# Pooling states gathered on chip, and attention scores of two heads side by side in three PSUM banks

**Trace summary.** One profiled execution on the slowest core, in us unless ns is written; L12 is line 12 of the kernel. 1 busy time (PEld: TensorE's weight loads), 2 busy tenths in 40 slices (PEclk: granted clock), 3 DMA queues, 4 the chain that ended last, 5 costly groups with the idle time before them and its releaser, 6 DMA issues.

```text
span 1090.4 us, 17126 instructions; the slowest of 8 cores (1083.7 to 1090.4 us)
## 1 busy us (share of the span) xinstructions
PE 1045.7 (96%) x6867; PEld 983.8 (90%) x6867; DVE 575.9 (53%) x1211; ACT 445.1 (41%) x824; POOL 0.2 (0%) x4
## 2 busy tenths in 40 slices
PE   6998999999989999999999999999999888899996
PEld 5997788899989999999999999998998667889895
DVE  5336554375953343434343333358857257876765
ACT  4414633232643514142423233335624346554551
POOL 0000000000000000000000000000000000000000
PEclk9999999999989999999999999999999989899998
DMA  8603122143313332423232422113136837776730
GB/s 236 213 1 122 39 68 83 41 115 117 117 39 97 97 116 78 116 78 116 78 116 64 130 60 77 41 58 116 59 116 167 247 121 236 236 238 223 259 124 26
DMA packets 41826, 127.59 MB, mean 117 GB/s; under 512 B 8964, under 2 KB 12948, under 8 KB 40980
## 3 DMA queue, kind: packets, MB, share of 16 engines
q1 hardware_dynamic: 41172, 118.02, 34.4%
q10 hardware_dynamic: 576, 8.48, 2.6%
HBM read 122.93 MB, written 12.03 MB: 124 GB/s over the span
## 4 chain that ended last, share of the span: by engine, by line
PE 89%; DMA 4%; DVE 4%; ACT 1%; issue 1%; SPq 0%; DVEq 0%; ACTq 0%
PE PS L1731 61%; PE PS L1747 8%; PE PS L1765 5%; PE PS L2159 4%; PE PS L2153 3%; DMA WR<-in_w 2%; DMA Z<-in_x 1%; PE PS L2042 1%; DMA TH<-in_th 1%; PE PS L1832 1%; PE PS L1879 1%; PE PS L1854 1%; PE PS L2103 1%; DVE WSA L1099 1%; PE PS L1826 1%
## 5 line engine op out<-in xcount | busy, mean ns | idle before, releaser
L1731 PE MATMUL PS<-XS,WSB 128*128 128x324 f32 x1824 | 276.0, 312 | 1.6 <-issue 0.9
L1731 PEld LDWEIGHTS PS<-XS,WSB 128*128 128x128 f32 x1824 | 272.2, 188 | 3.1 <-issue 2.1
L1731 PE MATMUL PS<-XS,WSA 128*128 128x324 f32 (+4 forms) x1392 | 243.4, 333 | 12.2 <-DVE XS L1118 9.6
L1731 PEld LDWEIGHTS PS<-XS,WSA 128*128 128x128 f32 x1392 | 225.5, 191 | 25.4 <-issue 13.2
L1731 PE MATMUL PS<-HID,WSA 128*128 128x324 f32 x1152 | 173.2, 310 | 1.7 <-DVE Z L1269 1.7
L1731 PEld LDWEIGHTS PS<-HID,WSA 128*128 128x128 f32 x1152 | 170.6, 188 | 2.4 <-DVE Z L1269 2.4
L1269 DVE TENSOR_TENSOR Z<-Z,PS 128x324 f32<-128x324 f32 x144 | 70.1, 492 | 120.5 <-PE PS L1731 95.4
L1099 DVE TENSOR_TENSOR WSA<-WR,WSA 128x1024 fp32r<-128x1024 f32 x95 | 115.9, 1222 | 28.6 <-ACT WSA L684 28.5
L684 ACT ACTIVATE WSA<-WR 128x1024 fp32r<-128x1024 f32 x94 | 97.5, 1048 | 80.2 <-PE PS L1731 45.0
L869 ACT ACTIVATE RT<-PS 128x324 f32<-128x324 f32 x64 | 28.1, 440 | 223.8 <-PE PS L1731 223.8
L1352 DVE TENSOR_TENSOR HID<-ST,HID 128x324 fp32r<-128x324 f32 x64 | 31.8, 496 | 143.4 <-ACT HID L878 143.4
(11 more groups left out here) (282 smaller groups left out, 1034.5 us busy)
## 6 DMA issues: line engine op xcount, KB each, us to landing
WR<-in_w SPq DMA_DIRECT2D x179, 512.0 KB, 4.3
out_d_ks<-in_cache_d_k ACTq DMA_DIRECT2D x8, 510.0 KB, 4.1
out_d_vs<-in_cache_d_v ACTq DMA_DIRECT2D x8, 510.0 KB, 5.5
TH<-in_th SPq DMA_DIRECT2D x10, 320.0 KB, 5.6
TBD<-in_tbd SPq DMA_DIRECT2D x3, 1024.0 KB, 10.1
TBS<-in_tbs SPq DMA_DIRECT2D x8, 320.0 KB, 3.4
KCD<-in_kc SPq DMA_DIRECT2D x4, 640.0 KB, 5.7
VCD<-in_vc SPq DMA_DIRECT2D x5, 512.0 KB, 9.1
```

Of the source, the lines that this page charges most:

```text
L1731: last = pe.matmul(unit_bank(key)[:, 0:w], ws(t)[:, a, o:o + P], src[:, b_, k, c0:c0 + w], start=(k == 0 and n == 0), stop=(k == nk - 1 an ...
```

**Timings so far.**

| | value |
|---|---|
| time, median of 3 | 1095.62 us (1094.47 to 1099.39) |
| the profiled execution's own time | 1092.19 us |
| span of its slowest core | 1090.4 us |
| spans of the 8 cores | 1083.7 to 1090.4 us |
| mean granted TensorE clock of the cores | 0.985 to 0.991 |
| TensorE busy | 1045.7 us (96%) |
| VectorE busy | 575.9 us (53%) |
| ScalarE busy | 445.1 us (41%) |
| chain of waits through TensorE | 89% of the span |
| DMA packets, under 512 bytes | 41826, 8964 |

**Reference program.**

```python
def odd_mixer(x, pos, hist, w_in, b_in, w_group, scale, w_out, b_out):
    proj = x @ w_in + b_in
    u, q, k, v = jnp.split(proj, [C_WIDTH, C_WIDTH + D_QKV, C_WIDTH + 2 * D_QKV], axis=-1)
    ...
        parts = [banded_window_attn(q, k, v, d, w // d, slopes) for w, d in D_BRANCHES]
        u_hist = jnp.zeros((Bn, POOL_MAX - 1, C_WIDTH), u.dtype)
    ...
    y_d = combine_branches(parts).reshape(Bn, T, D_QKV).astype(x.dtype)
    u_all = jnp.concatenate([u_hist, u], axis=1)
    pooled = multi_pool_minus_identity(u_all, T, pos).astype(x.dtype)
    y_c = jnp.einsum('btgc,gcd->btgd', pooled.reshape(Bn, T, C_GROUPS, C_GROUP_WIDTH), w_group)
    y_c = y_c.reshape(Bn, T, C_WIDTH) * scale
    mix = jnp.concatenate([y_c, y_d], axis=-1) @ w_out + b_out
    return mix, (u_all[:, -(POOL_MAX - 1):], new_k, new_v)
```

**Patch.** The pooling states are copied on ScalarE into two small tiles, CPO and CSO, and stored by two transfers in place of eight. Single-head score jobs are issued in pairs: the two heads, one on rows 0 to 63 and one on rows 64 to 127, write columns 0 to 1,279 of banks 0 to 2, in four matmuls whose order keeps the two heads out of the shared bank at the same time. Transposes move to banks 3 and 4, values to bank 5, and the products of the mixers keep banks 6 and 7. The four pooled products are spread over slots 5 to 8, and the load of BS stands ahead of the fifth load of TH.

```diff
-SLOT_SV, SLOT_OUT, SLOT_GW, SLOT_MIX = 12, 14, 9, 11
+SLOT_SV, SLOT_OUT, SLOT_MIX = 12, 14, 11
+
+GW_AT = {5: 0, 6: 1, 7: 2, 8: 3}
 
 O1_EARLY = 3
...
         units += [(("v1", j, g), T_OIN + 12 + j, "a") for j, g, k0, nk in V1_AT[i] if k0 + nk == KC]
-        units += [(("gw", c), T_GW, "v") for c in range(4) if i == SLOT_GW]
+        units += [(("gw", GW_AT[i]), T_GW, "v")] if i in GW_AT else []
     units += [(("o1", m), T_O1 + m, "v") for m in range(8)]
     for b in range(N_HB):
...
+def bank_of(u):
+
+    key = UNITS[u][0]
+    if key[0] in ("h", "gc", "gb"):
+        return 6 + u % 2
+    if key[0] == "v1":
+        return 7 if key[1:] in ((0, 1), (1, 1)) else 6
+    if key[0] == "gw":
+        return 7
+    if key[0] == "o1":
+        return (6, 7, 0)[key[1] % 3]
+    return 5 + u % 3
+
+
+BANK, BANK_BEFORE = [], []
+_held = {}
+for _u in range(len(UNITS)):
+    _b = bank_of(_u)
+    BANK.append(_b)
+    BANK_BEFORE.append(_held.get(_b))
+    _held[_b] = _u
 
...
+        CPO = at("CPO", [P, 4, 16], t + 23072)
+        CSO = at("CSO", [P, 4, POOL_HIST], t + 23328)
         KCD = at("KCD", [P, 4, NB_D * P], o_z)
...
         PSF = PS[:, :, :].rearrange("p a f -> p (a f)")
+        TURN = PSF[:, 3 * 512:5 * 512]
+        TURN_B = TURN.rearrange("p (b f) -> p b f", f=P)
+
+        def single_scores(second):
+
+            o = 1536 - NK if second else 0
+            return PSF[:, o:o + NK]
 
         def sem(name):
...
                 weight(t)
+            sp.wait_ge(states_out, 1)
+            sp.dma_start(io["c_p"].rearrange("p c k i -> p c (k i)"), CPO[:, :, :]).then_inc(stored_c, 16)
+            sp.dma_start(io["c_ps"][:, :, :], CSO[:, :, :]).then_inc(stored_b, 16)
             weight(T_GW)
             th_load(2)
             old_values(0)
             th_load(3)
             old_values(1)
             sp.wait_ge(pooled_done, 4)
-            for c in range(4):
-                sp.dma_start(io["c_p"][:, c, :, :], U[:, c, C_D + 384:C_S].rearrange("p (k i) -> p k i", k=4)[:, :, 28:32])\
-                  .then_inc(stored_c, 16)
-                sp.dma_start(io["c_ps"][:, c, :], US[:, c, NS:]).then_inc(stored_b, 16)
+            sp.dma_start(BS[:, :], io["bs"][:, :]).then_inc(bs_in, 16)
             th_load(4)
             old_values(2)
-            sp.wait_ge(stored_c, 16 * 4)
-            sp.dma_start(BS[:, :], io["bs"][:, :]).then_inc(bs_in, 16)
             old_values(3)
             th_load(5)
...
             for t in range(T_OIN + 8, T_OIN + 12):
                 w_high(t)
             act.wait_ge(kn_mm, 1)
             act.activation(KN1[:, :], PS[0:NS, 4, :], ACT.Copy).then_inc(kn_evac, 1)
+            result_taken(act, ("u1", 3, 1))
+            for c in range(4):
+                act.activation(CPO[:, c, :].rearrange("p (k i) -> p k i", k=4),
...
                     dve.wait_ge(pta_mm, n - 1)
-                dve.wait_ge(sa_mm, n + 1)
+                dve.wait_ge(sa_mm, n + 2 if 8 <= n < 16 and n % 2 == 0 else n + 1)
                 for i, (head, o) in enumerate(heads):
-                    ins = dve.tensor_tensor_reduce(out=SMA[0:r, s, o:o + w], in0=PSF[0:r, o:o + w], in1=table_a(n, head)[0:r, :],
+                    src = single_scores(n % 2) if 8 <= n < 16 else PSF[0:r, o:o + w]
+                    ins = dve.tensor_tensor_reduce(out=SMA[0:r, s, o:o + w], in0=src, in1=table_a(n, head)[0:r, :],
...
             def d_bias(n):
                 k = JOBS_D.index(n)
-                dve.wait_ge(sd_mm, k + 1)
+                dve.wait_ge(sd_mm, k + 2 if n in FIRST_D else k + 1)
                 if n in ("s1", "s2"):
...
                     dve.wait_ge(ptd_mm, TURNS.index(n - 2) + 1)
-                dve.tensor_tensor_reduce(out=SM1[:, s, :], in0=PSF[:, 0:NK], in1=TH[:, s, :], scale=1.0, scalar=-NEG,
+                dve.tensor_tensor_reduce(out=SM1[:, s, :], in0=single_scores(n in SECOND_D), in1=TH[:, s, :], scale=1.0, scalar=-NEG,
...
                     d_norm(JOBS_D[i - 1])
-                if i in (SLOT_GW, SLOT_GW + 1):
-                    for c in (0,) if i == SLOT_GW else (2, 3):
-                        pooled_out(c)
+                if i - 1 in GW_AT:
+                    pooled_out(GW_AT[i - 1])
...
 
-                u = AT[key]
-                if u >= 3:
-                    by, n = TAKEN[u - 3]
+                u = BANK_BEFORE[AT[key]]
+                if u is not None:
+                    by, n = TAKEN[u]
                     pe.wait_ge(taken_v if by == "v" else taken_a, n)
+                if key == ("o1", 2):
+
+                    pe.wait_ge(sd_min, len(JOBS_D))
...
 
+            pairs = [0]
+
+            def pair_scores(queries, keys, done):
+
+                for k0, k1, half in ((512, NK, 0), (P, NK, 1), (0, 512, 0), (0, P, 1)):
+                    if (k0, half) == (0, 1):
+                        pe.wait_ge(part_mm, pairs[0])
+                    last = pe.matmul(single_scores(half)[:, k0:k1], queries[half], keys[half][:, k0:k1], start=True, stop=True)
+                    if (k0, half) == (512, 0):
+                        pairs[0] += 1
+                        last.then_inc(part_mm, 1)
+                    if k0 == 0:
+                        last.then_inc(done, 1)
+
             def a_scores(n):
                 heads, w = job_a(n)
+                if 8 <= n < 16 and n % 2:
+                    return
                 if n:
                     pe.wait_ge(sa_min, n)
                 else:
...
                             k0 = C_D + (b_ - 1) * P
                             last = pe.matmul(PSF[:, o:o + 256], q, KTA[r, k0:k0 + 256], start=True, stop=True)
                 elif n < 16:
-                    half, c = divmod(head_a(n), 4)
-                    r = slice(half * HD, half * HD + HD)
-                    k0 = C_S - P
-                    for o, kw in ((0, 512), (512, P)):
-                        last = pe.matmul(PSF[:, o:o + kw], Y[r, c, C_S:C_E], KTA[r, k0 + o:k0 + o + kw], start=True, stop=True)
+                    pair_scores([Y[half * HD:half * HD + HD, (n - 8) // 2, C_S:C_E] for half in range(2)],
+                                [KTA[half * HD:half * HD + HD, C_S - P:C_S - P + NK] for half in range(2)], sa_mm)
+                    return
                 else:
                     pe.wait_ge(sample_a_in, 48)
...
             def d_scores(n):
                 k = JOBS_D.index(n)
+                if n in SECOND_D:
+                    return
                 if k:
                     pe.wait_ge(sd_min, k)
                 else:
                     result_taken(pe, ("q1", 3))
+                if n in FIRST_D:
+                    c = heads_d(n)[0] // 2
+                    pair_scores([YQ[half * HD:half * HD + HD, 4 + c, NS:NS + P] for half in range(2)],
+                                [K1T[half * HD:half * HD + HD, c, C_D:C_D + NK] for half in range(2)], sd_mm)
+                    return
                 if n in ("s1", "s2"):
                     pe.wait_ge(kc_in, 16 * 4)
                     pe.wait_ge(qbd_ready, 1)
...
             for i in range(N_SLOTS):
-                if i != SLOT_GW + 1:
-                    v1_part(i)
+                v1_part(i)
                 for n in TURNS_AT[i]:
                     d_turn(n)
                 for n in VALUES_AT[i]:
                     d_values(n)
-                if i == SLOT_GW + 1:
-
-                    v1_part(i)
-                if i == SLOT_GW:
-
-                    ready(T_GW)
-                    pe.wait_ge(po_lo, 1)
-                    for c in range(3):
-                        packed(("gw", c), [(T_GW, c * P)], PQ[:, c:c + 1, :])
                 if i < len(JOBS_D):
                     d_scores(JOBS_D[i])
+                if i in GW_AT:
+                    if GW_AT[i] == 0:
+
+                        ready(T_GW)
+                        pe.wait_ge(po_lo, 1)
+                    c = GW_AT[i]
+                    packed(("gw", c), [(T_GW, c * P)], PQ[:, c:c + 1, :])
                 if i in V1_TURNED_IN:
                     v1_turn(V1_TURNED_IN.index(i))
                 if i == SLOT_OUT:
                     d_turn("out")
-                if i == SLOT_GW:
-                    packed(("gw", 3), [(T_GW, 3 * P)], PQ[:, 3:4, :])
                 if i >= N_SLOTS - O1_EARLY:
                     o1_pooled(i - N_SLOTS + O1_EARLY)
 
```

More of the change, by code:

```diff
@@ L441, in unit_bank @@
         def unit_bank(key):
-            return PS[:, 5 + AT[key] % 3, :]
+            return PS[:, BANK[AT[key]], :]
         def ws(t):
@@ L666, in _ @@
             sp.wait_ge(stored_a, 16 * 4)
-            sp.wait_ge(stored_b, 16 * 9)
+            sp.wait_ge(stored_b, 16 * 6)
+            sp.wait_ge(stored_c, 16)
             sp.wait_ge(stored_d, 16 * 5)
@@ L738, in a_turned @@
                     act.wait_ge(oa_mm, values_before(n))
-                src = PS[:, 2:4, :].rearrange("p a (b f) -> p (a b) f", f=P)
+                src = TURN_B
                 if n < 16:
@@ L969, in d_turned @@
                 act.wait_ge(ptd_mm, k + 1)
```

(41 more changed lines are left out.)

27 lines of the change are left out of this document (12 added, 15 removed).

**Forecast.** TensorE was taken to bound both mixers. From 1095.6 us, 9.5 for pairs and 6 for odd-mixer waits were subtracted and 1.5 for banks added, giving 1081.6 us; predicted 1082 us, between 1075 and 1091.

**Outcome.** Change in run time: -1.1%.

The changed kernel took 1083.74 us (median of 4, the lowest 1082.58) against 1095.53 us, a ratio of 0.9887 with a 95% interval of 0.9863 to 0.9912. The profiled execution took 1083.81 us, its slowest core 1082.0 us.

A forecast was written before the change was run, and what follows sets the result against it.

The forecast's parts named there:

- The score pairs: Both mixers: two single-head jobs side by side cost TensorE about 1.35 us, not 2.54; eight pairs gain 9.5 us.
- The waits of the odd mixer: Odd mixer: pauses of 2.9 and 1.9 us and about 3 us of lowered clock go; 7.8 us, 6 counted.
- the later stretch: Odd mixer, behind the pauses: clock granted at 0.74 for 13 us, with 11.5 us busy TensorE, costing about 3 us.
- the load of TH: Odd mixer: TensorE stands still 2.9 us on this load, which took 10.85 us behind eight small-piece stores in the queue.
- The price of the new bank plan: Mixers' products: two banks for three leave an evacuation one product's time, and VectorE waits for both heads; 1.5 us charged.
- the way to the other side: Both mixers: two banks cause evacuation waits, 30 us together, and more clock drops; 1110 us; slower by over 0.5% given 0.04.

**Why the prediction was right.**

The direction, the time (forecast 1081.6 us as the sum and 1082 us as the likeliest; measured 1083.7 us) and the range held. The main cause of the outcome is TensorE's chain made shorter in two ways, each worth nearly all of the net gain: with the score pairs undone in the changed kernel the ratio to the kernel before went from 0.9887 to 0.9975 (9.6 us), and with the eight small-piece stores put back it went to 0.9975 as well (9.6 us). The two do not add up to the result, since the new bank plan gives 8.5 us back where it meets the old rotation. Two terms of the sum were mis-sized, one too small by 2 to 6 us of gain, the other by about 7 us of cost. That the forecast came within about 2 us of the time is in part luck, since these errors cancel.

The score pairs, forecast at 9.5 us. Right in mechanism and size. The forecast read from four heads of 256 columns on alternating halves of the rows (1.07 us for 1,024 columns) that two heads would run side by side, and put a pair at 1.35 us. It took 1.28 us, as long as one head did (1.27 us), and undoing the eight pairs cost 9.6 us.

The waits of the odd mixer, counted at 6 us out of 7.8. Right that these waits would go, too small. The stores of whole rows alone, in the kernel before, gave a ratio of 0.9930 (7.7 us), and the spread products alone gave 0.9960 (4.4 us), together 12.1 us. The profiles of these two kernels show less, 5.8 and 2.6 us off the odd mixer in the mean of the cores, 8.4 us together, against an execution of the kernel before that was a short one. So the term was too small by 2 to 6 us. Two things were missed. The forecast read one core, on which the pause before the scores of the cached keys was 2.9 us, and over the eight cores it was 2.1 to 5.0 us (mean 3.7). And behind that pause too TensorE was slow: the 16 matmuls took 3.61 us, and 1.92 us without the pause, which the forecast charged only for the later stretch.

The forecast said that the load of TH, the bias of the scores, was late because of the eight stores ahead of it in the queue. That the stores' form did it is shown: with only the form changed, two stores of rows in the old place, the ratio was 0.9934 and the pause was gone on every core, and the change of order beside it (0.9930) gave nothing more. In the kernel before, TH landed 7.2 to 13.1 us after its issue on all eight cores, and with the two stores of rows 3.0 to 4.7 us after it. On four cores (0, 3, 5, 6) it was also issued late, since SyncE needed 6.5 to 10.3 us to issue the eight stores, one of them taking 2.85 to 5.22 us. On the other four no issue stretched and the eight took 4.0 us, but the pause was nearly as long (mean 3.5 us, against 3.9 us on the first four). On two of these, cores 1 and 7, the pause lay before the second part of those scores and ended not with TH but with BS, their own bias, which SyncE issued only when stores had landed and which took 12.1 and 12.6 us more. So a load held up behind the stores was right, and BS, with its wait for a landing, was not in the forecast.

The price of the new bank plan, charged at 1.5 us. About right for the place it was charged for, and the larger part was put at nothing. The forecast expected TensorE to wait inside the mixers, where products have two banks in place of three, and gave 30 us of such waits as the way to the other side. Inside the mixers only 0.9 us on a pooled product and 1.0 us for ScalarE appeared, on every core, and both are gone with the pairs undone. The two large new waits lie at the joints where the two-bank plan meets the three-bank rotation, which the forecast did not count. There the first product on the far side takes the bank of the product just before it, so it waits for an evacuation that VectorE had always done late: 3.4 us on every core before the output projection (0.7 us before), and 3.1 to 7.1 us before the first product of V (0 to 2.7 us before, on the scores). The clock fell behind both (0.79 and 0.69 granted on the slowest core), and made the matmuls behind them 1.6 and 2.1 us slower in the mean of the cores. With the rotation outside the mixers turned by two places, one line, the ratio went from 0.9887 to 0.9809, about 8.5 us. The intervals of the two just touch, and they come from two chips, but the traces agree: over the eight cores the waits at the joints fell by 6.1 us and the slower matmuls behind them by 2.9 us.

The sum of what was measured apart, 9.6 + 7.7 + 4.4 - 8.5 = 13.2 us, is near the 12.4 us (0.0113 of 1095.5) that the change gave. The difference is well within the intervals, which are 0.0019 to 0.0028 either way, and 0.0055 for the turned rotation. Some of it may be real: with the stores back, the pause before the cached keys was larger (mean 4.9 us) in the changed kernel than before (3.7 us), so the parts are not independent.

**What to carry to other kernels.**

When a stage gets its own plan of buffers, look at the two joints first: which buffer does the first user outside take, and who still holds it. A rotation that is safe inside each plan can put neighbours into the same bank where the plans meet, and one line may mend it.

On a queue that also issues loads, count the pieces of a store and not its bytes. Eight stores of 62 KB together held back two loads that a later stage waited for, on some cores in the queue and on others on the way to landing. And read a pause on all cores before pricing it, what ended it too, together with the length of the same matmuls behind it.

**What the runs showed of the hardware.**

A load issued behind stores in small pieces landed late on every core, and on some cores the issues stretched too: TH took 7.2 to 13.1 us to land behind the eight stores, and 3.0 to 4.7 us behind two stores of rows. The kernel before, SyncE's queue on core 0, the profiled core, where issues stretch:

```profile
836.92 0.39 SPq L627 DMA_DIRECT2D out_c_p<-U  x1
...
839.40 2.85 SPq L629 DMA_DIRECT2D out_c_ps<-US  x1
842.30 0.59 SPq L627 DMA_DIRECT2D out_c_p<-U  x1
...
843.48 3.35 SPq L596 DMA_DIRECT2D TH<-in_th  x1
```

And on core 2, where none does:

```profile
834.79 0.51 SPq L629 DMA_DIRECT2D out_c_ps<-US  x1
835.34 0.43 SPq L596 DMA_DIRECT2D TH<-in_th  x1
```

On core 0 the first five are issued in about half a microsecond each, then the sixth takes 2.85 us and the load behind the eighth 3.35 us. Four cores are like this, and on four the eight leave in 4.0 us, while TH on core 2 lands only 13.05 us after its issue. The Trainium skill, "DMA: Bandwidth & Descriptors", Issuing engines are not separate DMA queues, says that the time a sequencer needs to start a transfer is usually small relative to the transfer. On core 2 this holds, at most 0.51 us of issue against 5.8 us to landing (medians of the stores). On core 0 it does not for the sixth store, 2.85 us where the stores of 60-byte pieces landed 8.4 to 10.2 us after their issue. Why issues stretch on some cores only, and whether the late landing comes from the stores' packets alone, was not tried apart.

On the chip of the result TensorE's clock fell from the higher to the lower of its two levels (2.4 and 1.2 GHz) behind most of the pauses of 3 to 7 us, but a pause does not cost a fixed amount, nor one in proportion to its length. In the changed kernel the same pause of 3.4 us before the same 96 matmuls made them 1.5 us slower on five cores, 2.4 us slower on two and not slower on one, core 6, where the clock stayed at 1.00. Behind the second joint a pause of 7.1 us cost 2.2 us, and one of 3.3 us cost 2.6 us. In the kernel before, 2.9 us of waiting cost 1.7 us in the 16 matmuls behind it.
